# Attention with the values as stationary operand, two heads side by side, and the probabilities scaled before the transpose

### What is the reference?

```python
# A (mask of the selected keys) and B (decay and causal mask) alike
logits = q @ k.T * HEAD_DIM ** -0.5 + mask_or_decay      # HEAD_DIM = 64
p = softmax(logits, axis=-1)
o = p @ v                                                # (queries, 64)
# later: oa.reshape(tokens, 6 * 64) @ w_br_a, ob.reshape(tokens, 6 * 64) @ w_br_b
```

### What was edited?

The exponentials go to one of four buffers. VectorE takes the reciprocal of each head's sum as soon as it is there, and ScalarE multiplies the probabilities by it in place, one item later, behind the next exponential. TensorE transposes the scaled probabilities, into three PSUM banks by turns. For every second item a value pair follows: for each key block the values (64 columns) are the weights and the transposed probabilities (128 columns) are streamed, one head to PSUM partitions 0 to 63, the next to 64 to 127. The result is already transposed, so the scaling of the output, its three transposes per tile and mixer and their bank go. The transposed probabilities lie in four buffers over queries in z that are no longer needed.

```diff
--- before.py
+++ after.py
@@ -382,8 +382,9 @@
         bqP = [hTf[:, 0:3 * NTOK].rearrange("p (b n) -> p b n", b=3), bq_odd]
         bkT = hTf[:, 3 * NTOK:3 * NTOK + 3 * KEYS].rearrange("p (b n) -> p b n", b=3)
         akT = hTf[:, 3 * NTOK + 3 * KEYS:3 * NTOK + 4 * KEYS]
-        probs = [pp[:, 0, i, :] for i in range(2)]
-        probsT = [pp[:, 1, i, :] for i in range(2)]
+        probs = [pp[:, i // 2, i % 2, :] for i in range(4)]
+        probsT = [z[:, 0:4, c:c + P] for c in (AQ, AQ + P, AQ + 2 * P, BQ)]
+        TBANK = (3, 4, 7)
         poolm = pp[:, :, :, :].rearrange("p a b n -> p (a b) n")
         zf = z[:, :, :].rearrange("p t n -> p (t n)")
 
@@ -482,7 +483,7 @@
         at_ready, at_evac_act, at_evac_dve = sem("at_ready"), sem("at_evac_act"), sem("at_evac_dve")
         s_ready, mx_ready, p_ready = sem("s_ready"), sem("mx_ready"), sem("p_ready")
         pt_ready, pt_evac, pv_done = sem("pt_ready"), sem("pt_evac"), sem("pv_done")
-        o_evac, ot_ready, ot_evac = sem("o_evac"), sem("ot_ready"), sem("ot_evac")
+        rinv_ready, pn_ready, ot_evac = sem("rinv_ready"), sem("pn_ready"), sem("ot_evac")
         b_ready, b_evac, m_ready = sem("b_ready"), sem("b_evac"), sem("m_ready")
         r_ready = sem("r_ready")
         sg_ready, hid_ready = sem("sg_ready"), sem("hid_ready")
@@ -1289,38 +1290,35 @@
                         return
                     t = items[j][0]
                     if b == 0:
-                        pe.wait_ge(p_ready, base + j + 1)
-                        if j >= 2:
-                            pe.wait_ge(pt_evac, base + j - 1)
+                        pe.wait_ge(pn_ready, base + j + 1)
+                        if j >= 3:
+                            pe.wait_ge(pt_evac, base + j - 2)
                     c0, kr, _ = key_blocks(t)[b]
-                    last = nc.tensor.transpose(ps[0:kr, 3 + j % 2, b * P:b * P + ROWS[t]],
-                                               probs[j % 2][0:ROWS[t], c0:c0 + kr], ident[0:ROWS[t], 0:ROWS[t]])
+                    last = nc.tensor.transpose(ps[0:kr, TBANK[j % 3], b * P:b * P + ROWS[t]],
+                                               probs[j % 4][0:ROWS[t], c0:c0 + kr], ident[0:ROWS[t], 0:ROWS[t]])
                     if b == len(key_blocks(t)) - 1:
                         last.then_inc(pt_ready, 1)
 
-                def value_block(j, b):
-
-                    if not 0 <= j < NATT or b >= len(key_blocks(items[j][0])):
-                        return
+                def value_pair(j):
+
                     t, m, h = items[j]
-                    tm = j // AH
-                    if b == 0:
-                        pe.wait_ge(pt_evac, base + j + 1)
-                        if h == 0 and tm >= 2:
-                            pe.wait_ge(o_evac, NTM * L + tm - 1)
-                    _, kr, src = key_blocks(t)[b]
-                    if src == "past":
-                        v = past[:, HD:2 * HD] if m == 0 else past[:, 576 + h * HD:576 + (h + 1) * HD]
-                    else:
-                        c = AV if m == 0 else BV + h * HD
-                        v = z[0:kr, src, c:c + HD]
-                    final = b == len(key_blocks(t)) - 1
-                    last = mm(ps[0:ROWS[t], 5 + tm % 2, h * HD:(h + 1) * HD], probsT[j % 2][0:kr, b * P:b * P + ROWS[t]],
-                              v, start=(b == 0), stop=final)
-                    if final:
-                        last.then_inc(pv_done, 1)
-
-                for i in range(NATT + 5):
+                    tm, r = j // AH, ROWS[t]
+                    pe.wait_ge(pt_evac, base + j + 2)
+                    if h == 0 and tm >= 2:
+                        pe.wait_ge(ot_evac, NTM * L + tm - 1)
+                    blocks = key_blocks(t)
+                    for b, (_, kr, src) in enumerate(blocks):
+                        for u in range(2):
+                            if src == "past":
+                                v = past[:, HD:2 * HD] if m == 0 else past[:, 576 + (h + u) * HD:576 + (h + u + 1) * HD]
+                            else:
+                                c = AV if m == 0 else BV + (h + u) * HD
+                                v = z[0:kr, src, c:c + HD]
+                            last = mm(ps[u * HD:(u + 1) * HD, 5 + tm % 2, h // 2 * P:h // 2 * P + r], v,
+                                      probsT[(j + u) % 4][0:kr, b, 0:r], start=(b == 0), stop=(b == len(blocks) - 1))
+                    last.then_inc(pv_done, 1)
+
+                for i in range(NATT + 3):
                     rest = 0
                     if i < NATT:
                         t, m, h = items[i]
@@ -1346,21 +1344,8 @@
                         last.then_inc(s_ready, 1)
                     for b in range(SAMPLE):
                         transpose_block(i - 2, rest + b)
-                        value_block(i - 3, b)
-                    j = i - 4
-                    if 0 <= j < NATT and j % AH == AH - 1:
-
-                        t, m, h = items[j]
-                        tm = j // AH
-                        pe.wait_ge(o_evac, NTM * L + tm + 1)
-                        if tm:
-                            pe.wait_ge(ot_evac, NTM * L + tm)
-                        r = ROWS[t]
-                        c = BQ if m else AQ
-                        for q in range(3):
-                            last = nc.tensor.transpose(ps[:, 7, q * P:q * P + r], z[0:r, t, c + q * P:c + (q + 1) * P],
-                                                       ident[0:r, 0:r])
-                        last.then_inc(ot_ready, 1)
+                    if i % 2 == 0 and i >= 4:
+                        value_pair(i - 4)
                 pe.wait_ge(ot_evac, NTM * (L + 1))
 
                 with pe.Fori(0, 2) as it:
@@ -1802,27 +1787,33 @@
 
                 base = NATT * L
 
-                def ot_copy(j):
+                def ot_copy(tm):
+                    t, m, _ = items[tm * AH]
+                    act.wait_ge(pv_done, 3 * (NTM * L + tm + 1))
+                    A(oT[:, 3 * m:3 * m + 3, tok(t)],
+                      ps[:, 5 + tm % 2, 0:384].rearrange("p (q n) -> p q n", q=3)[:, :, 0:ROWS[t]], ACT.Copy).then_inc(ot_evac, 1)
+
+                def scale_probs(j):
                     t, m, h = items[j]
-                    tm = j // AH
-                    act.wait_ge(ot_ready, NTM * L + tm + 1)
-                    A(oT[:, 3 * m:3 * m + 3, tok(t)],
-                      ps[:, 7, 0:384].rearrange("p (q n) -> p q n", q=3)[:, :, 0:ROWS[t]], ACT.Copy).then_inc(ot_evac, 1)
+                    r, w = ROWS[t], KW[t]
+                    act.wait_ge(rinv_ready, base + j + 1)
+                    A(probs[j % 4][0:r, 0:w], probs[j % 4][0:r, 0:w], ACT.Copy, scale=rinv[0:r, j // AH % 2, h:h + 1])\
+                        .then_inc(pn_ready, 1)
 
                 for i in range(NATT):
                     t, m, h = items[i]
                     r, w = ROWS[t], KW[t]
-                    tm = i // AH
                     act.wait_ge(mx_ready, base + i + 1)
-                    if i >= 2:
-                        act.wait_ge(pt_ready, base + i - 1)
-                    if h == 0 and tm >= 2:
-                        act.wait_ge(o_evac, NTM * L + tm - 1)
-                    A(probs[i % 2][0:r, 0:w], ps[0:r, i % 3, 0:w], ACT.Exp, bias=nmax[0:r, i % 12:i % 12 + 1], scale=1.0 if m else -1.0,
-                      accum_out=rsum[0:r, tm % 2, h:h + 1]).then_inc(p_ready, 1)
-                    if i >= 5 and (i - 5) % AH == AH - 1:
-                        ot_copy(i - 5)
-                ot_copy(NATT - 1)
+                    if i >= 4:
+                        act.wait_ge(pt_ready, base + i - 3)
+                    A(probs[i % 4][0:r, 0:w], ps[0:r, i % 3, 0:w], ACT.Exp, bias=nmax[0:r, i % 12:i % 12 + 1], scale=1.0 if m else -1.0,
+                      accum_out=rsum[0:r, i // AH % 2, h:h + 1]).then_inc(p_ready, 1)
+                    if i:
+                        scale_probs(i - 1)
+                    if i >= 9 and (i - 9) % AH == 0:
+                        ot_copy((i - 9) // AH)
+                scale_probs(NATT - 1)
+                ot_copy(NTM - 1)
 
                 act.wait_ge(outs_done, 160 * (L + 1))
                 for k in range(KD):
@@ -2277,7 +2268,13 @@
                     V.tensor_tensor(halves(gate), pair(f % 4), halves(gate), ALU.mult).then_inc(b_evac, 1)
 
                 base = NATT * L
-                for i in range(NATT + 3):
+                for i in range(NATT + 2):
+                    j = i - 1
+                    if 0 <= j < NATT:
+                        t, m, h = items[j]
+                        r, at = ROWS[t], (j // AH % 2, slice(h, h + 1))
+                        dve.wait_ge(p_ready, base + j + 1)
+                        V.reciprocal(rinv[0:r, at[0], at[1]], rsum[0:r, at[0], at[1]]).then_inc(rinv_ready, 1)
                     if i < NATT:
                         t, m, h = items[i]
                         r = ROWS[t]
@@ -2293,29 +2290,17 @@
```

(20 more changed lines are left out.)

### Where does the old version spend its time?

One profiled execution on the slowest core, in us unless ns is written; L12 is line 12 of the kernel. 1 busy time (PEld: TensorE's weight loads), 2 busy tenths in 40 slices (PEclk: granted clock), 3 DMA queues, 4 the chain that ended last, 5 costly groups with the idle time before them and its releaser, 6 DMA issues.

```text
span 2169.6 us, 43856 instructions
## 1 busy us (share of the span) xinstructions
PE 2084.1 (96%) x17037; PEld 1835.1 (85%) x17037; DVE 1120.2 (52%) x2207; ACT 885.6 (41%) x1675; POOL 440.4 (20%) x280
## 2 busy tenths in 40 slices
PE   6999999999999999999999999999999999999994
PEld 5777999777999999999888999778978888888873
DVE  4043943555543333334145923655356767766778
ACT  5334322331242222223334322331267777777764
POOL 1333432000000000000334431000041333222352
PEclk8999999988999999999999999989999999999997
DMA  9774221602243233223553230002388888888882
GB/s 319 249 249 133 86 89 40 200 1 73 78 117 92 66 105 99 67 81 96 193 193 119 78 97 20 15 1 84 103 280 283 264 299 276 283 278 281 272 299 95
DMA packets 227502, 328.35 MB, mean 151 GB/s; under 512 B 7806, under 2 KB 150796, under 8 KB 226812
## 3 DMA queue, kind: packets, MB, share of 16 engines
q1 hardware_dynamic: 219072, 303.41, 42.8%
q0 software_dynamic: 5632, 18.41, 2.6%
q10 hardware_dynamic: 2668, 4.71, 0.6%
HBM read 310.29 MB, written 26.16 MB: 155 GB/s over the span
## 4 chain that ended last, share of the span: by engine, by line
PE 90%; DVE 4%; ACT 2%; issue 2%; DMA 2%; POOL 0%; ACTq 0%; DVEq 0%; SPq 0%; POOLq 0%
PE ps L1558 18%; PE ps L1171 16%; PE ps L1521 11%; PE ps L1112 10%; PE ps L1019 6%; PE ps L1543 5%; PE ps L1496 4%; PE ps L1332 3%; PE ps L1318 3%; PE ps L1041 2%; PE ps L1296 2%; PE ps L1480 2%; PE ps L1461 1%; PE ps L986 1%; PE ps L1099 1%
## 5 line engine op out<-in xcount | busy, mean ns | idle before, releaser
L1171 PE MATMUL ps<-hH,slotsR 128*128 128x272 f32 x1536 | 293.7, 291 | 2.3 <-ACT oT L1771 2.1
L1558 PE MATMUL ps<-hR,wR 128*128 128x272 f32 x2016 | 253.0, 288 | 1.8 <-DVE wR L2354 1.8
L1558 PEld LDWEIGHTS ps<-hR,wR 128*128 128x128 f32 x2016 | 252.7, 188 | 2.0 <-issue 2.0
L1171 PEld LDWEIGHTS ps<-hH,slotsR 128*128 128x128 f32 x1536 | 243.9, 190 | 3.2 <-issue 2.7
L1171 PE MATMUL ps<-hL,slotsR 128*128 128x272 f32 x768 | 223.0, 290 | 0.0
L2354 DVE TENSOR_TENSOR wR<-slots,wR 128x1024 fp32r<-128x1024 f32 (+1 forms) x76 | 82.4, 1085 | 245.9 <-ACT wR L1655 245.8
L1655 ACT ACTIVATE wR<-slots 128x1024 fp32r<-128x1024 f32 (+1 forms) x76 | 72.0, 948 | 282.7 <-PE ps L1558 279.4
L2494 DVE TENSOR_TENSOR w_moreR<-w_more,high 128x512 fp32r<-128x512 f32 x216 | 170.0, 848 | 25.2 <-ACT high L1875 14.3
L1875 ACT ACTIVATE high<-w_more 128x512 fp32r<-128x512 f32 x256 | 156.3, 633 | 49.1 <-PE ps L1521 25.3
L2494 DVE TENSOR_TENSOR slotsR<-slots,high 128x512 fp32r<-128x512 f32 (+1 forms) x208 | 131.0, 684 | 84.1 <-PE ps L1496 60.9
L1112 PE MATMUL ps<-slotsR,hH 128*128 128x250 f32 (+1 forms) x608 | 170.4, 280 | 0.0
(11 more groups left out here) (414 smaller groups left out, 4273.4 us busy)
## 6 DMA issues: line engine op xcount, KB each, us to landing
w_more<-in_moe_w_down SPq DMA_DIRECT2D x32, 1024.0 KB, 5.0
slots<-in_w_in SPq DMA_DIRECT2D x24, 1024.0 KB, 5.2
slots<-in_ada_w SPq DMA_DIRECT2D x19, 1024.0 KB, 7.2
slots<-in_w_in SPq DMA_DIRECT2D x18, 1000.0 KB, 6.7
slots<-in_moe_w_gate SPq DMA_DIRECT2D x16, 1024.0 KB, 5.7
slots<-in_moe_w_up SPq DMA_DIRECT2D x16, 1024.0 KB, 5.2
w_more<-in_moe_w_gate SPq DMA_DIRECT2D x16, 1024.0 KB, 5.3
w_more<-in_moe_w_up SPq DMA_DIRECT2D x16, 1024.0 KB, 5.4
```

What stands on the lines that cost most here:

```text
L1171: last = mm(ps[:, 2 * out_pair + a, 0:HALF], w[:, c], r[:, n], start=(k == i == 0), stop=(k == KD - 1 and i == 2))
L1558: last = mm(ps[:, 2 * out_pair + h, 0:HALF], wR[:, buf, a, k * P:(k + 1) * P], rhs(k, b)[:, c], start=(first and k == 0 and i == 0), stop= ...
```

### What were the times without the change?

| | before |
|---|---|
| time, median of 3 runs | 2167.75 us (2164.27 to 2170.86) |
| profiled execution, span | 2169.6 us |
| TensorE busy | 2084.1 us (96%) |
| VectorE busy | 1120.2 us (52%) |
| ScalarE busy | 885.6 us (41%) |
| attention stage of layer 0 | 394.6 to about 498.7 us |
| attention stage of layer 1 | first exponential table load at 1349.4, last transposes of probabilities at 1460.7 us |

### Did it help?

The edit cost 2.4% of the run time.

| | before | after |
|---|---|---|
| time, median | 2166.01 us (4 runs, 2160.69 to 2170.86) | 2219.99 us (4 runs, 2212.2 to 2223.83) |
| ratio, 95% interval | | 1.0244, 1.0218 to 1.0269 |
| profiled execution, span | 2169.6 us | 2221.9 us |
| attention stage of layer 0 (end of the branch products before it to the start of those behind it, in the chain of waits) | 393.8 to 498.7, 104.9 us | 394.3 to 522.5, 128.3 us |
| attention stage of layer 1 | 1361.6 to 1463.9, 102.3 us | 1382.6 to 1512.7, 130.1 us |

The kernel became 54 us slower by the medians, 52.3 us by the two profiles, and 51.2 us of that lie in the two attention stages (the stage of layer 1 begins at 1361.6 us; the table load at 1349.4 us comes 12 us ahead of it). The forecast was 2175 us.

The account below looks back on a forecast made before the run. TensorE paced attention before; a longer loop through the scaling replaces that: 0.1 us more over 60 heads, 6 a layer, less 2 for final transposes, so 4 a layer, 8 in all. Forecast 2175 us, between 2154 and 2200.

Parts of the forecast that it names:

- Heads with the forget term took about 2.4 before and stay there: Attention stage: heads with the forget term were said to take about 2.4 us before and to keep that time.
- the ring over two heads: Attention at four blocks: transposes, value pair, scores, maximum, exponential, scaling and hand-overs, 4.7 us, or 2.35 a head against 2.05.
- 0.1 us more for each of 60 heads: Attention stage: each head 0.1 us slower, 6 us a layer, less 2 for the final transposes.
- Where TensorE's clock is halved, neither gain nor loss: Last two query tiles, clock at 0.50: VectorE and ScalarE a third busy, so neither gain nor loss counted.
- The value step: Attention on TensorE: weight-load-bound step becomes a 128-column stream of about 0.11 us, half saved if column halves run side by side.
- near 2190: Case for the value pair: if the column halves do not run side by side, it takes 1.8 us; kernel near 2190.
- The other side: Narrow tiles: lighter TensorE load lets them run at 1.4 us instead of about 1.8, 8 us less a layer, 2158; faster 0.31.

### Why was the prediction wrong?

The prediction was 2175 us, 7 us slower; measured were 54 us, outside its range. The direction and the kind of cause held: a ring of waits through the scaling, that is a chain of waits that comes back to the instruction it started from, and so sets how fast heads can follow each other. Its size did not, because a second, shorter ring was left out and the first was costed at one tile width only.

**The main cause.** ScalarE scales a head only behind the next head's exponential, and TensorE transposes it only then, while its own program has the scores for the following head behind those transposes. So every head waits for a ring of engines, each of which has time to spare. With the scaling alone added to the kernel before, without the new value step, the launch took 2221.0 us, as slow as the whole change (2219.99). With the whole change and only the transposes, copies and value products one head later in the programs it took 2150.92 us. In the attention stage of layer 0 the two made 126.4 and 93.5 us, against 104.9 before.

**"Heads with the forget term took about 2.4 before and stay there": the step that failed worst.** Two transposes of head i-2 stand between the three products that make the scores of head i. As soon as those transposes wait for the scaling, the scores of head i do so too, and a ring over one head closes: transposes and rest of the scores 0.7, maximum 0.70, exponential 0.78, scaling 0.62 and hand-overs, 2.92 us a head at four blocks. The diff leaves those lines where they were, which is why I passed over them. Over six heads the mean rose from 2.47 to 2.90 us at four blocks, from 1.93 to 2.48 at three and from 1.40 to 2.12 at two; the forget heads make 13.6 of the 23.3 us that layer 0 lost. The 2.4 us was also true of the widest tile only. With the decay and mask products put ahead of the transposes and nothing else changed the launch came down to 2199.59 us, so opening this ring gives back 20 of the 54 us (27 us in the two stages); the ring over two heads is then what is left.

**The ring over two heads, 4.7 us or 2.35 a head at four blocks: about right there, wrongly carried on.** The prediction added up transposes, value pair, scores, maximum, exponential and scaling of two heads. In the sparse heads at four blocks score products started 4.6 to 4.9 us apart for two heads. The parts were larger than in the sum (transposes 0.66 against 0.45, the pair 1.02 against 0.9, the exponential with its row sum 0.78 against 0.69) and the hand-overs smaller. But I then took 0.1 us more for each of 60 heads, and the sparse heads rose by 0.39 us at four blocks, 0.47 at three and 0.49 at two: in the chain of waits value pairs stood 4.34 us apart at three blocks and 3.45 at two, 2.17 and 1.73 a head against 1.75 and 1.28 before (the pairs that run there are still those of the wider tile before). The parts of the ring shrink less with the tile than TensorE's own work that paced the kernel before: the scaling takes 709, 604, 497 and 390 ns for 512, 384, 256 and 128 columns, the exponential 687, 580, 473 and 367. I had computed the widest tile, where TensorE had most to hide the ring behind.

**Where TensorE's clock is halved, neither gain nor loss: a wrong term as well.** In the last two query tiles of layer 0 the change cost 0.3, 0, 0 and 0.5 us a head in their four groups, about 5 us together. The first group had not been at half the clock before (the granted clock fell from 1.00 in the stretch from 460 to 470 us, and that group ended at 464.6), and for the forget heads of the last tile a ring is longer than TensorE's work even at 0.50: TensorE was busy for 7.58 us of the 10 from 510 to 520 us. In layer 1, whose stage grew by 27.8 us against 23.4 in layer 0, the granted clock was 0.50 from 1440 to 1450 us before and already 0.68 and 0.83 in the next two stretches of 10 us; in the changed kernel it was 0.50 from 1470 to 1510 us. No run separates what the longer stretch at half the clock costs there.

**The value step: near the forecast.** Sixteen products of 128 columns took 1.02 us (0.9 was forecast for a pair), 0.064 each, where a full-width transpose takes 0.11: the halves of the array ran side by side, so the condition for "near 2190", that they do not, never held. The score product behind a pair took 1.06 us where 0.91 had been counted. The gain of the step could not be seen in the change, because TensorE was no longer the limit: 128.3 us for the stage with it, 126.4 with the old one. With the transposes one head later, where TensorE is the limit again, the stage took 93.5 us against 104.9. How much of these 11.4 us the value step makes is not shown, as no run has the later transposes with the old value step.

**The other side.** A faster kernel, by a lighter TensorE, was put at 2158 us through the narrow tiles. It came, at 2150.92 us, but only with the transposes one head later, and in all tiles but the sparse heads at four blocks.

### What carries over to other kernels?

An added step in a software pipeline is costed twice: by its busy time, and by the rings it closes. Follow each engine's program in order: walk from the new wait to the next instruction behind it that others need, until the walk comes back, and divide by the number of heads it spans; also look at lines that the change does not touch but that stand behind the new wait. If such a ring is longer than the work of the busiest engine, move the consumer one turn later before judging the step itself: here that alone was worth 69 us of 2220. And do it for the narrow tiles, not only for the widest, as the fixed parts weigh more there.

### What did the runs show of the hardware?

Two products whose weights fill 64 columns each and whose outputs lie in PSUM partitions 0 to 63 and 64 to 127 overlap: 16 of 128 moving columns took 1.02 us, 0.064 us each, where a full-width transpose of 128 columns takes 0.11 us. No run has such products without their partner on the other half. The Trainium skill, "TensorEngine Tiling (Array Packing)", section Key Properties, says that different tiles can run weight loads and matmuls in parallel; the trace agrees for the two halves by that 0.064 us.

A score product at four blocks directly behind such a pair took 1.06 us in the chain, one behind full-width transposes 0.86 (kernel with the later transposes), so it took 0.2 us longer behind the pair. In the kernel before, behind full-width value products, it took 0.91. The same section of the Trainium skill says that a change of the tiling mode drains TensorE; the 0.2 us agree with that, but no run here separates it from other costs of the change of operands.

The granted clock fell from 1.00 to 0.50, that is from 2.4 to 1.2 GHz, in the attention stage of layer 0 of every kernel of this study, near the tile of the 32 new tokens, whatever the pace before it: TensorE had been busy for 10.00 of 10 us in the kernel before (fall in the stretch 460 to 470 us), and for 6.83 and 7.27 us of 10 in the two stretches up to 480 us in the changed one, which fell between 470 and 490 us. No run here tells what brings it about.
